# Unit 1's projections and features move into unit 0's middle and output stage

**Trace summary.** How to read it: one execution, slowest core, us unless ns; L and a number is a source line. 1 busy time by engine, 2 the same in 40 slices (tenths; PEclk the granted TensorE clock), 3 DMA queues, 4 the chain that set the end, 5 groups by cost and what they waited for, 6 DMA issues and landing times.

```text
span 1618.2 us, 32537 instructions; the slowest of 8 cores (1603.4 to 1618.2 us)
## 1 busy us (share of the span) xinstructions
PE 1517.6 (94%) x10696; PEld 776.0 (48%) x10696; DVE 837.4 (52%) x1767; ACT 811.5 (50%) x1674; POOL 387.9 (24%) x896
## 2 busy tenths in 40 slices
PE   5568899999999999999999999999999999999998
PEld 2344455444554455544444545544455444554443
DVE  5566753458515585245663377344861468413612
ACT  3255465533854458643364345644385544854412
POOL 4213221142201431014231152114220152111210
PEclk9869999999999999999999999999999999999999
DMA  9868869899978997889999999989998899996994
GB/s 171 174 131 173 173 110 219 157 160 195 211 157 164 180 179 156 200 172 158 188 195 209 165 189 192 222 165 163 195 198 175 158 159 154 201 195 142 157 200 100
DMA packets 90547, 281.65 MB, mean 174 GB/s; under 512 B 14192, under 2 KB 21488, under 8 KB 90384
## 3 DMA queue, kind: packets, MB, share of 16 engines
q0 software_dynamic: 58560, 189.73, 73.3%
q1 hardware_dynamic: 31152, 89.67, 17.1%
q10 hardware_dynamic: 672, 0.17, 0.0%
HBM read 429.31 MB, written 33.55 MB: 286 GB/s over the span
## 4 chain that ended last, share of the span: by engine, by line
PE 78%; DVE 6%; issue 5%; ACT 4%; DMA 4%; POOL 1%; SPq 1%; DVEq 0%; ACTq 0%; POOLq 0%
PE ps L1190 23%; PE ps L1173 23%; PE ps L927 6%; PE ps L1131 6%; PE ps L907 5%; PE ps L1065 4%; PE ps L1085 3%; PE ps L1012 2%; PE ps L1063 2%; DMA ws<-ffn_w 1%; DMA wm<-w_feat 1%; SPq L625 1%; PE ps L891 1%; PE ps L1067 1%; PE ps L1139 1%
## 5 line engine op out<-in xcount | busy, mean ns | idle before, releaser
L1173 PE MATMUL ps<-hT,ws 128*128 128x512 bf16 x2048 | 511.8, 382 | 0.0
L1190 PE MATMUL ps<-ws,fT 128*128 128x512 bf16 x1984 | 503.8, 379 | 3.3 <-DMA ws<-ffn_w 2.5
L845 POOL DMA_DIRECT2D ws<-ffn_w x252 | 136.2, 541 | 852.1 <-PE ps L1190 471.8
L1374 ACT ACTIVATE PT<-ps 128x512 bf16<-128x512 f32 (+3 forms) x544 | 261.6, 493 | 103.9 <-PE ps L1085 72.0
L1173 PEld LDWEIGHTS ps<-hT,ws 128*128 128x128 bf16 x2048 | 178.9, 98 | 168.0 <-issue 7.0
L1190 PEld LDWEIGHTS ps<-ws,fT 128*128 128x128 bf16 x1984 | 174.2, 98 | 159.2 <-issue 5.5
L1453 ACT ACTIVATE yb<-ps 128x512 f32<-128x512 f32 x200 | 119.4, 598 | 168.8 <-PE ps L1173 160.9
L1995 DVE TENSOR_TENSOR fT<-yb 128x512 bf16<-128x512 f32 x200 | 135.7, 693 | 104.3 <-ACT yb L1453 104.0
L1085 PE MATMUL ps<-vaug,PT 128*128 128x65 bf16 x1648 | 139.6, 195 | 0.4 <-ACT RG L1349 0.4
L1085 PEld LDWEIGHTS ps<-vaug,PT 128*128 128x128 bf16 x1648 | 106.8, 99 | 58.9 <-issue 2.3
L927 PE MATMUL ps<-hT,wm 128*128 128x512 bf16 x504 | 118.9, 383 | 10.8 <-DVE qx L1746 7.0
(11 more groups left out here) (292 smaller groups left out, 1990.2 us busy)
## 6 DMA issues: line engine op xcount, KB each, us to landing
ws<-ffn_w POOLq DMA_DIRECT2D x252, 512.0 KB, 11.8
xm<-x SPq DMA_DIRECT2D x32, 512.0 KB, 11.9
x_d<-xm SPq DMA_DIRECT2D x32, 512.0 KB, 7.9
xf<-x_d SPq DMA_DIRECT2D x32, 512.0 KB, 27.5
xm<-x_d SPq DMA_DIRECT2D x32, 512.0 KB, 14.9
wm<-w_feat POOLq DMA_DIRECT2D x28, 512.0 KB, 12.2
wm<-w_out POOLq DMA_DIRECT2D x28, 512.0 KB, 16.4
x_d<-xf SPq DMA_DIRECT2D x16, 512.0 KB, 11.2
```

The source lines that it names most:

```text
L845: dma(out=ffn_slot(v, k), in_=src).then_inc(*ffn_slot_in(v, k).inc("ffn", v, k))
L1173: t = T.matmul(ps[:, 4 + n % 4, :], lhsT=w, rhs=hT2[:, c, :], start=(c == 0), stop=(c == 7))
L1190: t = T.matmul(ps[:, 4 + ti, :], lhsT=fT[:, s8 * 4 + c, ti * 128:(ti + 1) * 128], rhs=slot[:, c * 512:(c + 1) * 512], start=(s8 == 0 and c ...
L1374: A.activation(out=PT[:, N % NPT, 0:ncol], in_=ps[:, n % 2, 0:ncol], func=AF.Exp, scale=SCALE).then_inc(*act_p.inc(N))
```

**Timings so far.**

| what | value |
|---|---|
| median of 3 runs | 1623.9 us (1617.24 to 1625.78) |
| the profiled execution, its own time | 1619.24 us |
| span of its slowest core (of 1603.4 to 1618.2) | 1618.2 us |
| PE busy in the span | 1517.6 us (94%) |
| DVE, ACT, POOL busy | 837.4, 811.5, 387.9 us |
| mean granted TensorE clock, eight cores | 0.981 to 0.985 |
| HBM read | 429.31 MB |

**Task.**

```python
h = rms_norm(x, pre_mix_norm[l])
z = einsum('bsd,de->bse', h, w_in[l])              # 1024 -> 1932
(c_val, c_gate, p_in, s_u, s_v, q, kc, vc, ks, vs, kw, vw, g) = split(z)
y_conv = silu(layer_norm(depthwise_conv31(c_val * sigmoid(c_gate)) + b))
y_pool = pool_group(p_in, ...)                     # windows 2, 4, 8, 16
y_sgu  = gelu(s_u) * (tril(w_s) @ layer_norm(gelu(s_v)) + b_s)   # chunks of 128
y_nsa  = nsa_group(q, kc, vc, ks, vs, kw, vw, g, ...)  # compressed + selected + window attention
x = x + rms_norm(concat(y_conv, y_pool, y_sgu, y_nsa) @ w_out[l], post_mix_norm[l])
h = rms_norm(x, pre_ffn_norm[l])
x = x + rms_norm(relu(h @ ffn_w1[l])**2 @ ffn_w2[l], post_ffn_norm[l])
```

**Change tried.**

- Unit 1's head is spread differently by `joined`: transposes from the end of unit 0's last feature to its `cw2`, `A` projections from there to attention step 33, `B` up to `ct`, features from `ct` on through the output stage.
- Unit 0's compression, convolution and attention run one after another, in banks 0 to 3 as in the other units; banks 4 to 7 are unit 1's.
- Unit 1 uses unit 0's pieces 0 to 8 of the weights (`shared`), which stay in `wm` and `fT`; unit 0's output weights go into `hT2` and two slots of `ws`.
- Unit 1's normed rows and gates are kept in `xf`, its rotated projections in `yb`; its rows are loaded after unit 0's `A` projections, its squares are taken between unit 0's features, and its rows scaled after feature 7.
- Unit 0's taps are expanded after the transposes' evictions, and not between its features; two memsets move from VectorE to GpSimd.

```diff
-    rows += first_middle() if u == 0 else middle()
+    rows += middle()
...
-        if u == 0 and n == 3:
-            rows += [(("sgu", 0), 0.9), (("sgu", 1), 0.9)]
...
-def first_middle():
-    rows = [(None, 0.5), (("hid", 0), 1.6), (("conv", 0), 3.5), (("cw2", 0), 0.3), (("conv", 1), 3.5), (("sel", 0), 0.1), (("ckT", 0), 0.1), (None, 0.5)]
-    rows += [(("cq", h), 0.3) for h in range(4)] + [(None, 1.0)] + [(("cp", h), 0.4) for h in range(4)]
-    return rows + [(("pool", 0), 0.3), (("pool", 1), 0.3), (None, 2.5)]
...
-    knots = [(0.0, mt(0, "s", 11)), (q["B1", 0], mt(0, "s", 32)), (q["feat", 4], mt(0, "out", 2)), (q["feat", 5], mt(0, "out", 7, 2)),
-             (q["hid", 0], 0.88), (1.0, 1.88)]
+    knots = [(0.0, mt(0, "feat", 8, 1)), (q["A1", 0], mt(0, "cw2", 0)), (q["B1", 0], mt(0, "s", 33)), (q["feat", 0], mt(0, "ct", 0)),
+             (q["qk", 0], mt(0, "out", 1)), (q["feat", 5], mt(0, "out", 5)), (q["feat", 6], mt(0, "out", 7, 2)), (q["hid", 0], 0.88), (1.0, 1.88)]
...
-            place = fTflat[:, 16 * 512:22 * 512] if u == 1 else PTflat
+            place = yb[:].rearrange("p n t -> p (n t)").bitcast(BF16) if u == 1 else PTflat
...
+        def normed(u):
+
+            return xfflat[:, 0:2048].bitcast(BF16).rearrange("p (i d) -> p i d", i=4) if u == 1 else hn[:]
+
+        def gate_of(u, ch):
+
+            return xfflat[:, 2048 + 512 * ch:2560 + 512 * ch] if u == 1 else tmpA[:, ch, 0:512]
...
-        def conv_bank(u):
-
-            return 0 if u else 4
...
-        def early(u, k):
-
-            return u == 0 and k >= 4
+        def shared(u, k):
+
+            return u == 1 and k < 9
 
         def turn(u, k):
 
-            return NPIECE * u + k - (10 if u else 0)
+            return k if u == 0 else k - 5 if u == 1 else NPIECE * (u - 2) + 9 + k
 
         def piece(u, k):
-            if early(u, k):
-                return fTflat[:, 2048 * ((k - 4) % 6):2048 * ((k - 4) % 6 + 1)]
+            if shared(u, k):
+                return piece(0, k)
+            if u == 0 and k >= 12:
+                return ws[:, k - 7, :]
+            if u == 0 and k >= 10:
+                return hT2[:].rearrange("p c t -> p (c t)")[:, 2048 * (k - 10):2048 * (k - 9)]
+            if u == 0 and k >= 4:
+                return fTflat[:, 2048 * (k - 4):2048 * (k - 3)]
             return wm[:, turn(u, k) % NWM, :]
 
         def piece_in(u, k):
-            return fm_in[(k - 4) % 6] if early(u, k) else wm_in[turn(u, k) % NWM]
+            if u == 0 and k >= 4:
+                return out_in[k - 10] if k >= 10 else fm_in[k - 4]
+            return wm_in[turn(u, k) % NWM]
 
         def user(u, k):
 
-            if early(u, k):
-                return (0, k - 6) if k >= 10 else None
+            if u == 0:
+                return None
             n = turn(u, k) - NWM
-            if n < 0:
-                return None
-            return (0, n) if n < NWM else divmod(n + 10, NPIECE)
+            if n < NWM:
+                return 1, n
+            if n < 9:
+                return 1, n + 5
+            uu, kk = divmod(n - 9, NPIECE)
+            return uu + 2, kk
...
+                    if u == 0:
+                        yield mt(0, "A", 3, 1)
+                        q.wait_ge(*pe_tok.at(0, "A", 3))
+                        for i in range(4):
+                            load_x(1, i, "n1")
...
-                if user(u, k) is None:
-                    return -1.0
                 if u == 0:
-                    return mt(0, "hid", 0, 1)
-                if u == 1 and k < NWM:
-                    return mt(0, "cp", 3, 3)
+                    return mt(0, "feat", 3, 4)
...
+                dma(out=lane[:], in_=C["c_lane"]).then_inc(*lane_in.inc())
+                load_taps(0)
...
-                    todo.append(("n1", 0, nt(u + 1, N1_GUESS, 2) if u else mt(0, "s", 2, 4)))
+                    todo.append(("n1", 0, nt(u + 1, N1_GUESS, 2) if u else mt(0, "feat", 5, 3)))
...
-                            yield 0.45 if n < 3 else mt(1, "B", 3, 5)
+                            yield mt(0, "cp", 3, 3) if n < 5 else mt(0, "out", 7, 1)
+                            if n >= 5:
...
-                    elif u == 1:
-                        q.wait_ge(*act_pool.at(0, 1))
-                        q.wait_ge(*dve_sgu.at(0, 1))
-                    else:
+                    elif u > 1:
...
                 for u in range(NU):
                     if u != 1:
                         yield from head(u)
+                    yield from compress(u)
+                    yield from convolve(u)
+                    yield from attend(u)
                     if u:
-                        yield from compress(u)
-                        yield from convolve(u)
-                        yield from attend(u)
                         yield from tail(u)
-                    else:
-                        yield from together(compress(u), convolve(u), attend(u))
...
                 for n in (0, 2, 4):
                     yield mt(u, "feat", n, 1)
                     feature(n)
+                    if u == 0 and n == 2:
+                        squares(1, 0)
+                        squares(1, 1)
                 yield mt(u, "qk", 1, 1)
                 q.wait_ge(*pe_qk.at(u, 1))
                 for a in range(2):
                     t = A.copy(qx[0:64, 2 + a, :], psb[64 * a:64 * a + 64, b0 + 2, 0:512])
                 t.then_inc(*act_q.inc(u))
                 if u == 0:
-                    first_copies(1)
+                    squares(1, 2)
+                    squares(1, 3)
...
                 if u == 0:
-                    V.memset(kwin[64:96, :], 0.0)
-                    V.memset(qx[64:128, :, :], 0.0)
+                    for b in range(8):
+                        spread_taps(0, b)
...
+                if u == 0:
+                    yield mt(0, "feat", 5, 1)
+                    n1_guess(1)
+                yield mt(u, "feat", 5, 2) if u != 1 else mt(0, "hT2", 3, 2)
                 q.wait_ge(*act_feat.at(u, 4))
                 q.wait_ge(*dve_cmp.at(u, "kv"))
                 V.tensor_copy(kvh[:, :, 0:15], kvp[:, :, 512:527])
                 V.tensor_copy(kvh[0:64, :, 15:16], kvp[0:64, :, 527:528]).then_inc(*dve_cmp.inc(u, "kept"))
                 pooling(u, 0)
+                if u == 0:
+                    for i in range(4):
+                        yield mt(0, "feat", 7, 3)
```

More of the change, by code:

```diff
@@ L437, in build_program @@
         fm_in = [dma_signal(f"fm_in{n}") for n in range(6)]
+        out_in = [dma_signal(f"out_in{n}") for n in range(4)]
         last_in = [dma_signal(f"last_in{n}") for n in range(4)]
@@ L445, in build_program @@
         gcopy_p = [dma_signal(f"gcopy_p{ch}") for ch in range(2)]
-        gcopy_a = [dma_signal(f"gcopy_a{ch}") for ch in range(2)]
         pe_hn = signal("pe_hn")
@@ L569, in ffn_slot_in @@
             return last_in[k - 28] if v == NU - 1 and k >= 28 else ws_in[(32 * v + k) % NWS]
-        def early_copies(u, ch):
-            return u == 0 and ch == 0
         def wait_shifted(q, u, ch):
             q.wait_ge(*gcopy[ch].at(u))
-            if not early_copies(u, ch):
-                q.wait_ge(*(gcopy_p if u else gcopy_a)[ch].at(u))
+            if u:
+                q.wait_ge(*gcopy_p[ch].at(u))
         def wait_copy(q, u, ch):
@@ L623, in mixer @@
                         for s in range(4):
-                            for b in range(4 if early_copies(u, ch) else 2):
+                            for b in range(2 if u else 4):
                                 dma(out=G[32 * s:32 * s + 32, 4 * ch + b, :], in_=gP[32 * b:32 * b + 32, ch, s % 2, s // 2:s // 2 + 270]).then_inc(*gcopy[ch].inc(u))
-                    if u == 0:
-                        for i in range(4):
-                            load_x(1, i, "n1")
                     if 0 < u < NU - 1:
@@ L771, in mixer @@
                 dma(out=w2kv[:], in_=P["cmp_w2"]).then_inc(*param_in.inc("all"))
[L772 to L774 removed]
+                G_.memset(kwin[64:128, :], 0.0).then_inc(*pool_zero.inc("kwin"))
+                q.wait_ge(*pool_zero.at("kwin"))
+                G_.memset(kslc[96:128, :], 0.0).then_inc(*pool_zero.inc("kslc"))
+                q.wait_ge(*pool_zero.at("kslc"))
                 layer(0)
@@ L784, in work @@
                 g = u % NG
-                pieces = list(range(10 if u == 0 else 0, NPIECE))
+                pieces = list(range((10, 9)[u] if u < 2 else 0, NPIECE))
                 todo = [("load", k, wm_time(u, k)) for k in pieces]
-                todo += [("copy", ch, mt(u, "feat", 2 * ch + 1, 3)) for ch in range(2) if u]
+                todo += [("copy", ch, mt(u, "feat", 2 * ch + 1, 3) if u > 1 else mt(0, "ot", 0, 3 + ch)) for ch in range(2) if u]
                 todo += [("pc", h, mt(u, "cq", h, 3)) for h in range(4)]
@@ L871, in wait_wm @@
             def wait_wm(u, k):
-                q.wait_ge(*piece_in(u, k).at(u, k))
+                uu = 0 if shared(u, k) else u
```

(53 more changed lines are left out.)

44 lines of the change are left out of this document (20 added, 24 removed).

**Estimate beforehand.** TensorE was taken to bound the kernel (94% busy), but to wait in the middle of unit 0. Removing 19 us against 6, 3 and 2 added gave 8 us earlier: 1616 us, range 1605 to 1629.

**After the run.** Run time stayed within half a per cent, down by 0.44%.

| | before | with the change |
|---|---|---|
| median of 17 runs | 1615.27 us | 1611.11 us |
| ratio, 95% interval | | 0.9956 [0.9937, 0.9974] |
| the same on a second chip (17 and 7 runs) | 1617.49 us | 1612.45 us, 0.9969 [0.9957, 0.9981] |
| span of the profiled execution, slowest core | 1618.2 us | 1612.0 us |
| mean of the eight spans | 1611.7 us | 1606.3 us |

The kernel is faster: by 7.1 us by the first ratio (0.0044 of 1615), by 5.0 us on the second chip, and by 4.2 us by the two medians of the first row, so by 4 to 7 us. The 1623.9 us ahead of the prediction was the median of the first three runs of the kernel before; over 17 runs it is 1615.3 us. Some executions on either side ran with a die at a lower clock; the ratios leave them out.

The account below looks back on a forecast made before the run.

Parts of the forecast that it names:

- The likeliest class of the forecast: Faster by over 0.5%, chance 0.46; within 0.5% had 0.40 and slower 0.14.
- The transposes no longer wait 4.1 us for rows: In the middle of unit 0's attention, unit 1's transposes stop waiting for scaled rows: 4.14 us removed.
- Projections fill waits of the compression, 7 us, nearly free: Unit 1's `A` projections, eight groups of four, move into TensorE's waits in unit 0's compression: an estimated 7 us removed.
- A steadier clock, 2 us: The granted clock of TensorE becomes steadier: an estimated 2 us removed.
- The taps' expansion leaves the features, 2.7 us: Taps expanded ahead of time free VectorE, for which unit 0's features waited: 2.70 us removed.
- Rows and squares on ScalarE, 3 us: ScalarE gets unit 1's squares and the DMA engines its rows earlier, where these are full: 3 us added.
- The feared stall: ScalarE stands at squares of rows not landed, holding back unit 0's features and compression: 11 us more, about 1627 us.
- The serial convolution costs 6 us: Unit 0's convolution and gating stand between compression and attention and no longer overlap the compression: some 6 us added.
- Waits for VectorE, 2 us: VectorE now has unit 1's share in the middle of unit 0: 2 us come back as waits.
- A feature in the output stage, 3 us: One more feature lies inside the output stage, in place of a wait of 3.05 us: 3 us removed.
- Unit 1's weights are not loaded again: The second load of weights, for unit 1, is listed among what is removed, with no time of its own.

**Why the prediction was right, and where it was not.**

**The outcome.** Forecast were 1616 us, from 1605 to 1629, and a gain of 8 us; measured were 1611.1 us and a gain of 4 to 7 us (ratios 0.9956 and, on a second chip, 0.9969; 4.2 us between the medians). The likeliest class of the forecast, faster by over 0.5%, did not come; the next, within 0.5%, did. The 1616 started from a time before of 1623.9 us, which later runs put at 1615.3, so the distance of 5 us is in the starting point.

The sum is near in good part by luck. Its largest gain, 7 us for projections that fill waits, belongs to a move that lost 4.2 us; the gains of 2.7 us from the taps and 3 us from one more feature were not found, nor were the costs of 6 us for the serial convolution and 3 us for rows and squares. What held is the gain from rows that are ready, larger than priced, and that from a steadier clock.

**The main cause** of the gain is that unit 1's rows are squared, normalized and scaled among unit 0's features and are ready before its attention. Two kernels differ in this alone, both with unit 1's transposes and projections beside the attention, each measured against the kernel before on its own chip: with late rows (squared and scaled during the first steps of the attention) the ratio was 1.0000 [0.9990, 1.0011], with early rows 0.9944 [0.9925, 0.9964]. FFN 0 then starts at 160.8 us instead of 168.2 (mean of the cores), 7.3 us earlier; 5.8 of these lie between attention and FFN 0, and the other 1.5, ahead of the attention, are hardly clear of the scatter. The account at the start of FFN 0 is: everything but the rows and the early block -0.2 us (168.2 against 168.4 before), rows early -7.3, block of transposes and projections moved forward +4.2, together -3.3 us; the changed kernel shows -3.0 and -3.3.

**"The transposes no longer wait 4.1 us for rows": the mechanism held, and it is worth more.** The prediction priced only the wait that named the rows. The squares, 1.05 us and a read of 0.19 us each, also run on ScalarE between the exponentials for which TensorE waits. So it was in the kernel before (slowest core, ScalarE's rows, then TensorE's):

```profile
87.25 1.05 ACT L1219 ACTIVATE fT<-xm 128x1024 bf16<-128x1024 f32 x1
...
88.30 1.05 ACT L1219 ACTIVATE fT<-xm 128x1024 bf16<-128x1024 f32 x1
...
89.33 0.58 ACT L1374 ACTIVATE PT<-ps 128x512 bf16<-128x512 f32 x1
```

```profile
90.06 0.48 PE L1063 MATMUL ps<-qx,kwin 128*128 128x384 bf16 x1 [1.98 <-ACT PT L1374]
```

Over the eight cores the waits for rows and for exponentials in the attention were together 9.6 us in the kernel before, 9.5 with late rows in the new order and 4.6 with early ones: 5 us less. The stage from attention to FFN 0 took 83.6 us with late rows and 77.7 with early ones. In the changed kernel itself, though, the wait for rows came back in another place: its transposes stand ahead of the compression and wait there for the rows, 4.26 us on the slowest core.

**"Projections fill waits of the compression, 7 us, nearly free": this step failed.** The block of unit 1's transposes and projections took 5.1 us out of the stage behind the start of attention (77.7 to 72.6 us) and put 9.4 us in front of it (83.1 to 92.5): it is a loss of 4.2 us. The kernel without it is the fastest one run, 1608.0 us against 1612.5. The transposes stood ahead of the compression product, which started at 62.4 us instead of 54.6; these 7.8 us are the most of the 9.4. Placed behind it they won 2.4 us of the 4.2 back. The rest is the chain of the compression, which runs through ScalarE, GpSimd and VectorE: the 32 transposes bring evictions, 2.42 us on ScalarE and 1.66 us on VectorE in all, into the same in-order queues, and with the transposes behind the compression product it took 24.9 us from there to the convolution, against 20.4 without the block. What the projections alone cost no run shows.

**"A steadier clock, 2 us": found, in about this size.** From attention to FFN 0 the mean granted clock was 0.87 before and 0.94 with the change. With early rows and the block beside the attention it was 0.94 too, and TensorE was busy for 62.1 us there instead of 65.6. Of these 3.5 us some 1.8 are products of the spatial gating (90.80 to 92.65 us in the slowest core before) that now stand ahead of the attention; the remaining 1.7 us are an estimate for the clock. Ahead of the attention, from 50 us on, the clock was lower than before, 0.68 against 0.76.

**"The taps' expansion leaves the features, 2.7 us": moved off the path.** The features do end 4.7 us earlier, more than forecast. But with that part alone the kernel stood at 0.9992 [0.9982, 1.0003]: TensorE's wait for the shifted copies ahead of the convolution was 8.0 us where it had been 3.0 (means of the cores). With the expansion put back in the changed kernel, FFN 0 started at 164.5 us against 165.1, since the compression there waits for unit 1's rows instead.

**"Rows and squares on ScalarE, 3 us": oversized.** The last feature started at 53.0 us with the squares among the features and at 52.7 without them. The feared stall, ScalarE standing at squares of rows that hadn't landed, was 0.2 to 2.7 us on the cores of two profiles of the changed kernel, far from the 11 us that the prediction named for a slower kernel.

**"The serial convolution costs 6 us": oversized.** With early taps, attention started at 83.4 us with the interleaved convolution, and with the serial one at 83.1 us (early rows) and 84.6 us (late rows): no cost that is clear of the scatter. The overlap was small before, by VectorE's timeline of the slowest core: it came to the compression's output (from 84.16 us) only behind the convolution's sums and statistics (79.85 to 84.16), and the first attention step waited 3.10 us for that.

```profile
79.85 0.69 DVE L1835 SCALAR_TENSOR_TENSOR tmpA<-ps,bc 128x512 f32<-128x512 f32 x1
...
84.16 0.17 DVE L1791 TENSOR_SCALAR cden<-ps 128x16 f32<-128x16 f32 x1
...
85.08 1.29 DVE L1803 TENSOR_TENSOR oacc<-ps,cden 128x512 f32<-128x512 f32 x2
```

```profile
85.92 0.58 PE L1063 MATMUL ps<-qx,kwin 128*128 128x512 bf16 x1 [3.10 <-DVE oacc L1803]
```

**"Waits for VectorE, 2 us": right in size for the part that was tested.** The serial convolution waits 8.3 us until VectorE has read the compression's output. With the normalization of the gating values moved behind the convolution's first half, this wait fell to 3.5 us and FFN 0 started 2.2 us earlier; the ratio, 0.9960 against 0.9969, doesn't separate the two kernels.

**"A feature in the output stage, 3 us": not found.** From the transposes of the attention's output to FFN 0 it took 40.6 us before and 40.0 after. The wait of 3.05 us ahead of the last features is gone, and waits of 2.74 and 1.46 us for the residual rows stand in its place.

**"Unit 1's weights are not loaded again".** This was counted as no gain of its own, and rightly: leaving that load out of the kernel before gave 1.0009 [0.9999, 1.0019].

**The slowest core gains more than the mean.** FFN 0 starts 3 us earlier, and the ratios say 5 to 7 us. The time is that of the slowest core. Averaged over the runs that the ratio of the second chip counts, the mean of the eight cores' spans fell by 2.1 us (1609.6 to 1607.5) and the span of the slowest core by 4.4 us (1615.7 to 1611.3). So some 2 us of the gain are cores that end closer together, and the mean gained about what the start of FFN 0 shows. With the block back beside the attention the mean fell by 6.8 us and the slowest by 8.6; with late rows as well, on another chip, the mean rose by 0.4 us and the slowest stayed. Why the cores end closer together is open.

**What to carry to other kernels.**

Price an idle stretch by the chain that makes it idle: work put there is free only if its evictions and its waits stand behind the chain's next link in every in-order queue, not just in TensorE's. When a wait names one producer, look at what the same preparation does to the other engines in that stage: late rows cost 5 us of waits in two orders of the instructions, of which 4.1 us bore the rows' name in one and 1.4 us in the other. And time freed ahead of a wait for something else is no gain: look at the next releaser before counting it.

**What the runs showed of the hardware.**

VectorE's operations slowed beside GpSimd's. In the changed kernel the second half of the values' normalization (four operations, two SBUF inputs each) ran beside four mask selections; the VectorE row and the GpSimd row:

```profile
73.38 3.07 DVE L1597 SCALAR_TENSOR_TENSOR vtok<-hn,nv,bc 128x256 bf16<-128x256 f32 x4
```

```profile
73.32 2.85 POOL L830 TENSOR_SCALAR_AFFINE_SELECT PT<-PT 128x512 bf16<-128x512 bf16 x4 [14.25 <-ACT PT L1324]
```

In the kernel before the same four took 1.67 us, at 88.13 us with GpSimd idle:

```profile
88.13 1.67 DVE L1607 SCALAR_TENSOR_TENSOR vtok<-hn,nv,bc 128x256 bf16<-128x256 f32 x4 [0.17 <-DVE hn L1599]
```

So the new order cost 1.4 us more there, on the engine that the convolution waits for. The same holds on all eight cores (3.07 or 3.08 us against 1.67), and with the normalization put back behind the first half of the convolution, in the changed kernel, away from the selections, it was again 1.67 us on all eight. The Trainium skill says of this in "SBUF — State Buffer", section "SBUF: two separate sides", that VectorE and GpSimd share a pair of ports under an exclusive lock, which a VectorE operation with two SBUF inputs takes only against a GpSimd operation that reads SBUF. This trace agrees in direction, with 3.07 against 1.67 us; whether the ports are the cause no run here shows.
